# Stick-breaking sums: a scan along the keys in place of a product with a triangle

**Trace summary.** One profiled execution on the slowest core, in us unless ns is written; L12 is line 12 of the kernel. 1 busy time (PEld: TensorE's weight loads), 2 busy tenths in 40 slices (PEclk: granted clock), 3 DMA queues, 4 the chain that ended last, 5 costly groups with the idle time before them and its releaser, 6 DMA issues.

```text
span 1132.6 us, 14442 instructions
## 1 busy us (share of the span) xinstructions
PE 1073.5 (95%) x6022; PEld 451.5 (40%) x6022; DVE 259.9 (23%) x482; ACT 151.1 (13%) x315; POOL 122.2 (11%) x140
## 2 busy tenths in 40 slices
PE   8999999999999999999999999999999999999986
PEld 7676444633434333333333333333333333333322
DVE  2345756621111111111111112111210111111112
ACT  2233222320000000000000001000100000000002
POOL 1357592400000000000000000000000000000000
PEclk9999999999999999999999999999999999999999
DMA  9943238899999999999999999999999999999996
GB/s 321 346 184 150 88 136 352 353 370 428 426 428 435 427 428 428 431 429 432 429 432 435 428 429 435 427 429 433 434 428 429 432 433 428 432 426 428 426 424 255
DMA packets 36705, 437.30 MB, mean 386 GB/s; under 512 B 4488, under 2 KB 5568, under 8 KB 16992
## 3 DMA queue, kind: packets, MB, share of 16 engines
q1 hardware_dynamic: 34752, 435.44, 91.5%
q10 hardware_dynamic: 1920, 1.39, 0.5%
HBM read 435.76 MB, written 1.06 MB: 386 GB/s over the span
## 4 chain that ended last, share of the span: by engine, by line
PE 56%; DMA 40%; DVE 2%; issue 1%; ACT 0%; SPq 0%; POOL 0%; POOLq 0%
DMA ring<-in_w_down_dram 29%; PE bank L1905 19%; PE bank L1942 13%; DMA ring<-in_w_gate_up_dram 11%; PE bank L1583 9%; PE bank L1567 5%; PE bank L1878 2%; PE bank L1872 2%; PE bank L1933 1%; PE bank L1667 1%; PE bank L1893 0%; PE bank L1927 0%; PE bank L1692 0%; DMA resid<-in_x_dram 0%; PE bank L1527 0%
## 5 line engine op out<-in xcount | busy, mean ns | idle before, releaser
L1905 PE MATMUL bank<-ring,gates 128*64 128x512 f32 x2048 | 472.2, 604 | 16.8 <-DMA ring<-in_w_gate_up_dram 16.8
L1942 PE MATMUL bank<-ring,gates 128*64 128x512 f32 x1008 | 225.5, 595 | 26.1 <-DMA ring<-in_w_down_dram 25.9
L1905 PEld LDWEIGHTS bank<-ring,gates 128*64 128x64 f32 x2048 | 139.2, 138 | 261.8 <-issue 230.8
L1415 DVE TENSOR_SCALAR gates<-bank 128x512 f32<-128x512 f32 x31 | 21.4, 692 | 709.4 <-PE bank L1905 709.4
L1942 PEld LDWEIGHTS bank<-ring,gates 128*64 128x64 f32 x1008 | 71.1, 137 | 175.5 <-issue 140.2
L709 POOL COPY expert_sel<-expert_row 96x64 bf16 x32 | 7.5, 233 | 843.7 <-PE bank L1872 838.1
L619 POOL TENSOR_TENSOR ring<-ring 128x512 f32<-128x512 f32 x60 | 82.6, 1409 | 67.0 <-DVE ring L1072 34.9
L1872 PEld LDWEIGHTS bank<-onehot,qkT 128*128 128x128 bf16 x1488 | 52.2, 118 | 25.2 <-issue 25.2
L1878 PE MATMUL bank<-gates,scatter_w 64*128 64x512 f32 x248 | 61.6, 615 | 0.0
L929 ACT ACTIVATE gates<-gates 128x512 f32<-128x512 f32 x32 | 20.2, 630 | 279.4 <-DVE gates L1415 279.2
L1872 PE MATMUL bank<-onehot,qkT 128*128 128x64 bf16 x1488 | 55.5, 198 | 0.0
(11 more groups left out here) (257 smaller groups left out, 646.9 us busy)
## 6 DMA issues: line engine op xcount, KB each, us to landing
ring<-in_w_gate_up_dram SPq DMA_DIRECT2D x44, 4096.0 KB, 28.1
ring<-in_w_down_dram SPq DMA_DIRECT2D x59, 2048.0 KB, 21.1
ring<-in_w_gate_up_dram SPq DMA_DIRECT2D x39, 2048.0 KB, 14.4
ring<-in_w_in_dram SPq DMA_DIRECT2D x9, 2048.0 KB, 15.4
ring<-in_w_down_dram SPq DMA_DIRECT2D x7, 1024.0 KB, 25.4
ring<-in_w_out_dram SPq DMA_DIRECT2D x2, 2048.0 KB, 8.7
ring<-in_w_in_dram SPq DMA_DIRECT2D x4, 512.0 KB, 7.3
ring<-in_w_proj_sb_dram SPq DMA_DIRECT2D x1, 2048.0 KB, 7.9
```

Of the source, the lines that this page charges most:

```text
L1415: V.tensor_scalar(gate_t, bank[4][:, :], SWIGLU_LIMIT, None, ALU.min).then_inc(gate_rd, 1)
L1905: ins = mm(bank[4 + i][SLOTS * c:SLOTS * (c + 1), :], xe[:, k, :], ring[:, base + k // 2, n0:n0 + CH], start=False, stop=k == KD - 1)
L1942: ins = mm(bank[to][SLOTS * c:SLOTS * (c + 1), :], rows, ring[:, place, j * D + c * CH:j * D + (c + 1) * CH], start=k == 0, stop=k == KD - 1)
```

**Timings so far.**

- median of 3 runs: 1134.88 us (1134.66 to 1135.31)
- profiled execution: 1134.32 us, span of its trace 1132.6 us
- PE busy: 1073.5 us (95%)
- DVE busy: 259.9 us (23%)
- ACT busy: 151.1 us (13%)
- POOL busy: 122.2 us (11%)
- chain that ended last: PE 56%, DMA 40%, DVE 2%

**Computes.**

```python
def stick_breaking_attention(q, k, v):
    """A[t,s] = sigmoid(z_ts) * prod_{s<j<t} (1 - sigmoid(z_tj)), s < t."""
    ...
        z = jnp.einsum('bhqd,bhkd->bhqk', qi, k).astype(jnp.float32) * scale
        causal = key_pos[None, :] < q_pos[:, None]
        log_keep = jnp.where(causal, -jax.nn.softplus(z), 0.0)
        tail = lax.cumsum(log_keep, axis=3, reverse=True) - log_keep
        a = jnp.where(causal, jnp.exp(jax.nn.log_sigmoid(z) + tail), 0.0)
        return jnp.einsum('bhqk,bhkd->bhqd', a.astype(v.dtype), v)

def reference(...):
    proj = rmsnorm(h, norm_mix_g[l]) @ w_in[l]
    ...
    merged = (sigmoid(g_sb) * (merge_heads(y_sb) @ w_proj_sb[l])
              + sigmoid(g_mb) * (merge_heads(y_mb) @ w_proj_moba[l]))
    h = h + merged @ w_out[l]
    h = h + moe_ffn(rmsnorm(h, norm_ffn_g[l]), ...)     # top 4 of 32 experts
    return rmsnorm(h, norm_final_g)
```

**Patch.** Stick-breaking scores are now laid out with queries on partitions, as in the other mixer. VectorE forms softplus in place, then takes the suffix sums along the keys with `tensor_tensor_scan`, reading backwards; a tile `restart` of ones, with a zero where a sum must begin anew (just at the query's own position), multiplies the running sum. VectorE subtracts the sums from the scores, ScalarE takes the exponential, GpSimd masks once, and TensorE turns the weights by three transposes a head; ScalarE copies them out of PSUM. The mask of softplus and the triangle products are gone. GpSimd's order of masks and weight sums is rewritten.

```diff
+        restart = sb("restart", [P, TRI], BF16)
-            link(nc.gpsimd.memset(neg_tri[:, :], -1.0))
...
+            link(nc.gpsimd.memset(restart[:, :], 1.0))
+            link(nc.gpsimd.affine_select(out=restart[:, 0:P], in_=restart[:, 0:P], compare_op=ALU.not_equal, fill=0.0,
+                                         base=1, pattern=[[1, P]], channel_multiplier=-1))
+            nc.gpsimd.affine_select(out=restart[:, P:TRI], in_=restart[:, P:TRI], compare_op=ALU.not_equal, fill=0.0,
+                                    base=1 - P, pattern=[[1, T]], channel_multiplier=-1).then_inc(consts, 1)
...
             def mask(t, ready):
                 nc.gpsimd.affine_select(out=diagonal(t), in_=diagonal(t), compare_op=ALU.is_gt, fill=0.0, base=0,
-                                        pattern=[[0, 2], [1, P]], channel_multiplier=-1).then_inc(ready, 1)
-            def keep_masks(p):
-                for b in range(2):
-                    pool.wait_ge(softplus, 2 * p + b + 1)
-                    mask(att_s[:, b, :], keep_rd)
+                                        pattern=[[0, 2], [-1, P]], channel_multiplier=1).then_inc(ready, 1)
             def weight_masks(p):
                 for b in range(2):
                     pool.wait_ge(weight_raw, 2 * p + b + 1)
-                    mask(att_w[:, b, :], weights_rd)
+                    mask(att_s[:, b, :], weights_rd)
...
-            keep_masks(0)
+            weight_masks(0)
+            weight_masks(1)
             for h in range(2):
                 pool.wait_ge(gate_in[0][h], 16)
-            weight_masks(0)
             first_sums(GATE_SB)
-            keep_masks(1)
             pool.wait_ge(prod_ps, 5)
             pool.wait_ge(w_sum[VALUES], 2)
             second_sums(GATE_SB)
-            weight_masks(1)
+            weight_masks(2)
             third_sums(GATE_SB)
-            keep_masks(2)
             for h in range(2):
                 pool.wait_ge(gate_in[1][h], 16)
             first_sums(GATE_MB)
-            weight_masks(2)
-            keep_masks(3)
             weight_masks(3)
...
-                        if p - 1 < SB_PAIRS:
-                            nc.scalar.activation(att_w[:, b, :], z, ACT.Exp).then_inc(weight_raw, 1)
-                        else:
-                            nc.scalar.activation(att_w[:, b, :], z, ACT.Copy).then_inc(probT_rd, 1)
+                        nc.scalar.activation(att_w[:, b, :], z, ACT.Copy).then_inc(probT_rd, 1)
...
+                    for b in range(2):
+                        act.wait_ge(below_rd, 2 * p + b + 1)
+                        nc.scalar.activation(att_s[:, b, :], att_s[:, b, :], ACT.Exp).then_inc(weight_raw, 1)
...
                 for b in range(2):
+                    z = z_bank[(2 * p + b) % 4][:, 0:TRI]
                     dve.wait_ge(ln_rd, 2 * p + b + 1)
-                    V.scalar_tensor_tensor(out=att_s[:, b, :], in0=z_bank[(2 * p + b) % 4][:, 0:TRI], scalar=0.0,
-                                           in1=att_e[:, b, :], op0=ALU.max, op1=ALU.add).then_inc(softplus, 1)
+                    link(V.scalar_tensor_tensor(out=att_s[:, b, :], in0=z, scalar=0.0, in1=att_e[:, b, :], op0=ALU.max,
+                                                op1=ALU.add))
+                    V.tensor_tensor_scan(att_a[:, b, ::-1], restart[:, ::-1], att_s[:, b, ::-1], 0.0, ALU.mult, ALU.add
+                                         ).then_inc(suffix_rd, 1)
+                    dve.wait_ge(suffix_rd, 2 * p + b + 1)
+                    V.tensor_tensor(att_s[:, b, :], z, att_a[:, b, :], ALU.subtract).then_inc(below_rd, 1)
...
-                        if sticks:
-                            if part == 0:
-                                ins = mm(z[:, 0:T], k[:, 0:P], q, start=True, stop=True)
-                            else:
-                                ins = mm(z[:, T:TRI], k[:, P:T], q[:, P:T], start=False, stop=True, skip_group_check=True)
+                        if part == 0:
+                            ins = mm(z[:, 0:P], q[:, 0:P], k[:, 0:P], start=True, stop=True)
                         else:
...
+                            ins = mm(z[:, P:TRI], q[:, P:T], k, start=True, stop=True)
...
-                        pe.wait_ge(keep_rd, 2 * p + b + 1)
-                        mm(z[:, 0:TRI], neg_tri[:, :], a[:, :], start=False, stop=True, skip_group_check=True)
-                        ins = mm(z[:, P:T], neg_one[:, :], a[:, T:TRI], start=False, stop=True, skip_group_check=True)
+                        pe.wait_ge(weights_rd, 2 * p + b + 1)
                     else:
                         pe.wait_ge(prob_rd, 2 * (2 * (p - SB_PAIRS) + b + 1))
-                        for i in range(3):
-                            ins = tp(z[:, i * P:(i + 1) * P], a[:, i * P:(i + 1) * P], ident[:, :])
+                    for i in range(3):
+                        ins = tp(z[:, i * P:(i + 1) * P], a[:, i * P:(i + 1) * P], ident[:, :])
                 ins.then_inc(mid_ps, 1)
             def mix_values(p):
-                if p < SB_PAIRS:
-                    pe.wait_ge(weights_rd, 2 * (p + 1))
-                else:
-                    pe.wait_ge(probT_rd, 2 * (p - SB_PAIRS + 1))
+                pe.wait_ge(probT_rd, 2 * (p + 1))
```

More of the change, by code:

```diff
@@ L129, in hybrid_layer @@
         ident = sb("ident", [P, P])
-        neg_tri = sb("neg_tri", [P, P])
+        restart = sb("restart", [P, TRI], BF16)
         neg_one = ring[:, 5, 7 * CH:7 * CH + P]
@@ L304, in hybrid_layer @@
         ln_rd = sem("ln_rd")
-        softplus = sem("softplus")
-        keep_rd = sem("keep_rd")
+        suffix_rd = sem("suffix_rd")
+        below_rd = sem("below_rd")
         mid_ps = sem("mid_ps")
@@ L578, in _ @@
             nc.gpsimd.memset(neg_one[:, :], -1.0).then_inc(consts, 1)
-            link(nc.gpsimd.memset(neg_tri[:, :], -1.0))
-            nc.gpsimd.affine_select(out=neg_tri[:, :], in_=neg_tri[:, :], compare_op=ALU.is_ge, fill=0.0, base=0,
-                                    pattern=[[-1, P]], channel_multiplier=1).then_inc(consts, 1)
+            link(nc.gpsimd.memset(restart[:, :], 1.0))
[3 more added lines that the diff above has]
+                                    base=1 - P, pattern=[[1, T]], channel_multiplier=-1).then_inc(consts, 1)
             nc.gpsimd.memset(ones_bf[:, :], 1.0).then_inc(consts2, 1)
@@ L795, in _ @@
                         act.wait_ge(u_out, 16)
-                    if p >= 1:
-                        act.wait_ge(softplus, 2 * p)
                     small = []
@@ L1636, in scores @@
                 if p >= 2:
-                    if p - 2 < SB_PAIRS:
-                        pe.wait_ge(weight_raw, 2 * (p - 1))
-                    else:
-                        pe.wait_ge(probT_rd, 2 * (p - 1 - SB_PAIRS))
+                    pe.wait_ge(probT_rd, 2 * (p - 1))
                 pe.wait_ge(unit_rd, unit_no[(K_SB if sticks else K_MB, j)] + 1)
@@ L1647, in scores @@
                         k = qkT[r0:r0 + HEAD_DIM, (4 if sticks else 12) + j, :]
-                        if sticks:
-                            if part == 0:
-                                ins = mm(z[:, 0:T], k[:, 0:P], q, start=True, stop=True)
-                            else:
-                                ins = mm(z[:, T:TRI], k[:, P:T], q[:, P:T], start=False, stop=True, skip_group_check=True)
-                        else:
[L1654 to L1657, removed]
+                        if part == 0:
+                            ins = mm(z[:, 0:P], q[:, 0:P], k[:, 0:P], start=True, stop=True)
+                        else:
+                            ins = mm(z[:, P:TRI], q[:, P:T], k, start=True, stop=True)
                 ins.then_inc(z_ps, 1)
```

**Effect.** The edit hardly moved the run time (+0.43%).

| | before | after |
|---|---|---|
| median | 1134.69 us (6 runs, 1134.38 to 1135.31) | 1138.93 us (6 runs, 1137.78 to 1141.42) |
| profiled execution | 1134.32 us, span 1132.6 us | 1138.72 us, span 1137.0 us |

The ratio is 1.0043, with a 95% interval of 1.0032 to 1.0053: the change makes the kernel slower by 4.2 us. The kernel after also spreads more from run to run, over 3.6 us instead of 0.9.

A forecast was written before the change was run, and what follows sets the result against it. TensorE was taken to bound the kernel where the change acts. Gains of 0.3 us in three pairs and 1.1 us in the first make 2.0; the last pair's mask, 1.5 us late, leaves 0.5: 1134.4 us, range 1132.4 to 1137.2.

The forecast's parts named there:

- a microsecond lost there is carried to the end: Where the change acts, TensorE bounds the kernel and delays the experts' weight stream; each microsecond carries through one for one.
- the transposes save 1.1 us a pair: TensorE, four stick-breaking pairs: six transposes (0.81 us) replace triangle products (1.93 us), gaining 1.12 us a pair, 4.5 in all.
- The first pair, covered by the long value product: First stick-breaking pair: the long value product covers the chain, so it gains the whole 1.1 us.
- the price of a scan by itself: VectorE's scan of one tile: between the sum's 0.5 us and twice that, taken as 0.9 us.
- the turn was to end 5.4 us after VectorE's sum began: TensorE's turn in three pairs: waits 1.2 us, ends after 5.4 us instead of 5.7, gaining 0.3 us each.
- the hand-overs: Passing work between engines in the weights' chain before TensorE's turn: about 0.3 us.
- GpSimd's queue was charged to the last pair: GpSimd's masks share one queue with weight sums; the last pair's mask comes about 1.5 us late.
- strongest way to slower: Scans of 1.5 us a tile add 1.2 us in three pairs, GpSimd's queue 2 us more: about 1139 us; slower 0.22.

**Why the prediction was wrong.**

**The main cause.** The kernel became slower by 4.2 us because the chain that makes the weights ready (sum, scan and subtraction on VectorE, exponential on ScalarE, mask on GpSimd) is not done when TensorE comes to its turn, the place in its program where it takes up a pair's weights, in three of the four pairs. TensorE waits 6.4 us in sum for the masks, and behind the waits of pair 2 its clock falls. With GpSimd's masks moved ahead of its weight sums, the kernel took 1139.93 us; with the same operations and, besides, VectorE's part moved one projection unit earlier in its program, it took 1131.89, TensorE waited no more than 0.4 us for any mask, and the granted clock was 1.00 from 64 to 130 us.

**Right: a microsecond lost there is carried to the end.** The four pairs lost 5.8 us by the timeline and 1.3 us came back two pairs later (below); of the 4.5 us that were left, the spans show 4.4.

**Right: the transposes save 1.1 us a pair.** In the runs where pair 1 waited for nothing (with the scan taken out, or with VectorE's part moved earlier), the stretch from its scores to those of pair 2 took 13.01 or 13.02 us against 14.14 before. The first pair, covered by the long value product, gained 1.07 us, as forecast.

**Right: the price of a scan by itself.** It was taken as 0.9 us a tile between bounds of 0.5 and 1.0; a scan undisturbed takes 0.96 us. The Trainium skill says, in "DVE: opcode table, instruction layouts, handler registers and perf-mode slots", section "Datapath and trigger behaviour", that the built-in scan runs at half throughput; the trace agrees, with 0.96 us against 0.56 us for an elementwise operation on the same tile, fixed part included.

**Wrong: the turn was to end 5.4 us after VectorE's sum began, and so 0.3 us earlier than before in each of three pairs.** In pairs 1, 2 and 3 it ended after 6.4, 8.8 and 6.1 us (5.6 to 5.7 before). In pair 1 VectorE took 4.2 us for the two tiles, not 3.8, and the last mask 1.10 us, not 0.41; the exponential and the transposes took about what they were priced at, and the hand-overs 0.15 us instead of 0.3. In pair 2 VectorE took 6.1 us. The larger error is that the durations came from rows of engines that ran undisturbed, and the longer chain puts VectorE's and GpSimd's operations side by side, where they disturb each other. The mask took 1.03 us beside a scan and 1.10 us beside a cast; with the scan taken out, pair 1's masks took 0.41 us. In pairs 1 to 3 of the kernel after, each of the five slowed masks ended 0.20 to 0.27 us after the VectorE operation beside it. Beside GpSimd's weight sums the scans took 1.77 and 2.01 us. The Trainium skill states the rule in "SBUF — State Buffer", section "Who interferes with whom": a VectorE instruction with two SBUF inputs contends with a GpSimd instruction that reads SBUF. The trace agrees: the scan reads two tiles in SBUF and is stretched and stretches; the subtraction, with one input in PSUM, took 0.56 us beside the sums as without them. The cast reads one tile, so this rule does not cover the mask beside it.

**Wrong: GpSimd's queue was charged to the last pair, at 1.5 us.** There no mask stood behind the sums. The queue struck pair 2, where the weight sums ended at 91.97 us and the first mask began only then, while TensorE already waited; the end of that turn was set by the second tile, whose scan took 2.01 us beside the sums. Putting the masks of pairs 2 and 3 ahead of the sums removed one of TensorE's two waits in pair 2 but not the other (1.69 us), and the kernel took 1139.93 us. Either the scans or the queue is enough to make TensorE wait: its waits for masks sum to 6.4 us with both, 4.1 us with the masks put ahead of the sums, 3.66 us with the scan taken out and the queue left as it was, and nothing with the scan out and the masks put ahead.

**Missing: a wait of TensorE costs more than its length.** The sum counted each wait once. In the kernel after, the waits of pair 2 were followed by a granted clock of 0.53 from 96 to 102 us, and the stretch from pair 3's scores to its mixing of values took 14.06 us instead of 11.40: 2.66 us for a stretch in which nothing waited, next to the 3.17 us that the turn of pair 2 itself lost. With 26 added products put into the waits of pair 2 that stretch took 11.40 us.

**Not foreseen, in the other direction: 1.30 us came back later.** Between the scores of pair 5 and those of pair 6 TensorE had waited 1.04 us for VectorE before, and did not after. There two of VectorE's sums over SBUF tiles took 0.41 and 0.42 us, where before, beside GpSimd's sums, they took 1.48 and 1.37.

The prediction's strongest way to slower was put at about 1139 us, by a scan of 1.5 us a tile in three pairs and 2 us of queue. Its terms add up to 1140.0 us, or to 1138.5 if the 2 us replace the 1.5 already charged to the queue. That it meets the measured time is luck: the scans were that slow in one pair only, the last pair's masks did not stand behind the sums, and the clock, which it leaves out, made up much of the rest.

**What stays open.** The price of the clock's fall was read from stretches of the traces and not measured by a run alone: the added products took 6.2 us, longer than the waits they filled. Why a wait of 1.57 us was followed by a fall in one run and not in two others, and one of 1.99 us in one run where 2.10 us was not in two others, is not settled; the wider spread of the kernel after would fit that, but only one execution of each kernel was profiled. With VectorE's part moved earlier the second masks also no longer met the casts (0.41 us), so the chain's lead and the contention were not told apart. The earlier start of VectorE's chain with GpSimd's order left as the change had it was not tried.

**What to carry to other kernels.**

When work moves from an engine that sets the time to a chain on others, compare the chain's length with the lead it has before the turn of that engine, and move its start as well: here the same operations cost 4.2 us or, started one unit earlier and with GpSimd's masks ahead of its sums, gained 2.7. Price two-input VectorE operations and GpSimd operations together where they can overlap, not from rows where each ran alone. Count a wait of TensorE of the lengths seen here (1.6 to 2.1 us) as possibly twice its length: behind three of the seven such waits that stood alone the clock fell, at 1.7 us each.

**What the runs showed of the hardware that was not expected.**

- TensorE's granted clock fell to about half behind waits of 1.57, 1.69 and 1.99 us, each alone in a stretch that was busy before and after. It cost 1.7 us in each of these three cases: 12.31 us instead of 10.63 for 48 products, 13.08 instead of 11.40 for the stretch from a pair's scores to its mixing of values, 5.40 instead of 3.70 for eight products. Waits of the same 1.57 us in two other runs, and waits of 2.10 us in two, were followed by no fall.
- A scan of a 128x384 tile takes 0.96 us alone and up to 2.01 us beside GpSimd's sums, and a mask takes 0.41 us alone and 1.03 us beside a scan: each engine is slowed by the other.
